# Two up-projection slabs without the shift, added back as a bias, and a last down-projection by tile and half tile with its own final norm

### Which function is being tuned?

```python
def ada_rmsnorm(x, g, shift, scale):
    return rmsnorm(x, g) * (1.0 + scale[:, None, :]) + shift[:, None, :]

def swiglu_ffn(h, w_in, w_out):
    gate, up = jnp.split(h @ w_in, 2, axis=-1)
    return (jax.nn.silu(gate) * up) @ w_out

def reference(x, c, w_mod, b_mod, ...):
    c_act = jax.nn.silu(c)
    mod = c_act @ w_mod[l] + b_mod[l]                           # (B, 9D)
    sh1, sc1, gt1, sh2, sc2, gt2, sh3, sc3, gt3 = jnp.split(mod, 9, axis=-1)
    h = ada_rmsnorm(x, g_ffn1[l], sh1, sc1)
    x = x + 0.5 * gt1[:, None, :] * swiglu_ffn(h, w_ffn1_in[l], w_ffn1_out[l])
    h = ada_rmsnorm(x, g_mix[l], sh2, sc2)
    x = x + gt2[:, None, :] * mixer(h)        # convolution half, recurrent half, projection
    h = ada_rmsnorm(x, g_ffn2[l], sh3, sc3)
    x = x + 0.5 * gt3[:, None, :] * swiglu_ffn(h, w_ffn2_in[l], w_ffn2_out[l])
    f_shift, f_scale = jnp.split(c_act @ w_fmod + b_fmod, 2, axis=-1)
    return ada_rmsnorm(x, g_final, f_shift, f_scale)
```

### Which lines change?

At the start: the 8 scale rows go to activation buffers instead of slab slots, the first two slabs (NB = 2) are issued once scale rows 1 and 3 are reduced, the second tile follows without waiting for the shift, and then the shift rows. `first_in` multiplies the two slabs with tiles that are scaled but not shifted (`h0`), multiplies the same slabs with the shift vector as a single column, and adds that as a bias in the SiLU and in the product after it. The shifted tiles (`B`) are made later, for columns 2 to 21. The store of the two slabs waits for the last shift row. At the end: in the last pair, `plain_out` runs for the first tile whole, then for each half (256 columns) of the second, reading the down weights each time, and each is followed by its own `final`. Three entries of `MIX` move.

```diff
+NB = 2
+W0 = 1
 SHARE = (7, 3)
 DMA_LOAD = 1.05
-MIX = [[(2, 4), (2, 16), (3, 2)], [(3, 8), (3, 18), (4, 7)], [(4, 10), (4, 20), (5, 7)], [(5, 14), (5, 17), (6, 11)]]
+MIX = [[(2, 4), (2, 16), (3, 2)], [(3, 3), (3, 18), (4, 1)], [(4, 10), (4, 20), (5, 6)], [(5, 14), (5, 17), (6, 11)]]
...
+                dma("SP", lambda b=b: b.ap, lambda s=src: s, D_SLAB, slot_sem(b), [], [b],
+                    prio=P.prio, after=() if early else (afters[q],) + tuple(paced[-2:-1]), lat=DMA_LAT if early else 6.0,
+                    sync=early)
...
-        mods(M_SC1, [None] * 8, True)
+        mods(M_SC1, [None] * 8, (vecs.lw,))
         gs_op(M_SC1, V_G1)
         P.prio = -20
-        sh1_last = mods(M_SH1, [None] * 8, True)
+        sh1_last = mods(M_SH1, [None] * 8, (mod_ops[M_SC1 + 5],))
+        sh16 = fixed("sh16", [128, 8], BF16)
+        cp(lambda: sh16.ap, lambda: modv[M_SH1].ap, [modv[M_SH1]], [sh16], dur=0.17)
...
+        def first_in(h0, H, slabs, shift):
+
+
+            got, bias_bank = [], bank_("bias")
+            for t2 in range(2):
+                for j, slab in enumerate(slabs):
+                    pair = []
+                    for e in range(2):
+                        bank = bank_("gu"[e])
+                        for kc in range(8):
+                            op = mms(bank, [(up_block(slab, kc, e), lambda t2=t2, kc=kc: h0[t2][kc].ap)], [slab, h0[t2][kc]], first=(kc == 0), last=(kc == 7),
+                                     prio=-5, hold=[bias_bank] if not got and e == 0 and kc == 0 else [])
+                        pair.append(bank)
+                    got.append((t2, j, pair, op))
+            n = 2 * len(slabs)
+            bank = bias_bank
+            for j, slab in enumerate(slabs):
+                for e in range(2):
+                    mms(bank, [(up_block(slab, kc, e), lambda kc=kc: shift.ap[:, kc:kc + 1]) for kc in range(8)], [slab, shift], cols=256,
+                        sub=slice(2 * j + e, 2 * j + e + 1), prio=-6)
+            b = new(1, "bias")
+            v = lambda i: b.ap.bitcast(F32)[:, i:i + 1]
+            cp(lambda: b.ap.bitcast(F32)[:, 0:n], lambda: bank.ap[:, 0:n], [bank], [b], dur=0.2)
+            P.ops[-1].prio = -6
+            ops = [None] * len(slabs)
+            for t2, j, (bg, bu), op in got:
+                hf, hk = divmod(j, HK)
+                s = new(2, "sg")
+                A("ACT", 0.69, lambda s=s, bg=bg, j=j: (lambda o, i, c: (lambda h: [h.activation(out=o, in_=i, func=AF.Silu, bias=c, scale=1.0)]))(s.ap, bg.ap, v(2 * j)),
+                  [bg, b], [s], tset=(SILU,), prio=250)
+                hd, hd_ap = H[2 * hf + t2][hk]
+                A("DVE", 0.75, lambda s=s, bu=bu, j=j, o=hd_ap: (lambda o, i, c, a: (lambda h: [h.scalar_tensor_tensor(
+                    out=o, in0=i, scalar=c, in1=a, op0=ALU.add, op1=ALU.mult)]))(o(), bu.ap, v(2 * j + 1), s.ap), [bu, b, s], [hd], prio=250)
+                ops[j] = op
+            return ops
...
-        def plain_out(H, slabs, fc, xs, g):
+        def plain_out(H, slabs, fc, xs, g, t2s=(0, 1), cs=slice(0, T)):
             ops = []
-            loaded = [xs[t2][fc].lw for t2 in range(2)]
-            for t2 in range(2):
+            n = cs.stop - cs.start
+            loaded = {t2: xs[t2][fc].lw for t2 in t2s}
+            for t2 in t2s:
                 for e in range(2):
                     bank = bank_("o")
                     for s, (k0, k1) in enumerate(KG):
                         nk = k1 - k0
                         w = lambda hf, i, s=s, nk=nk, e=e: (lambda: slabs[s].ap[:, 128 * ((hf if e == 0 else 3 - hf) * nk + i):][:, 0:128])
                         hs_ = [H[2 * hf + t2].q[s] for hf in range(2)]
-                        op = mms(bank, [(w(hf, k - k0), H[2 * hf + t2][k][1]) for hf in range(2) for k in range(k0, k1)],
-                                 [slabs[s]] + hs_, first=(s == 0), last=(s == 2), after=(loaded[t2], ins_[-1][-1]))
-                    add_out(bank, xs[t2][fc], e, 2 * fc + e, g)
+                        rhs = lambda hf, k, t2=t2: (lambda: H[2 * hf + t2][k][1]()[:, cs])
+                        op = mms(bank, [(w(hf, k - k0), rhs(hf, k)) for hf in range(2) for k in range(k0, k1)],
+                                 [slabs[s]] + hs_, first=(s == 0), last=(s == 2), after=(loaded[t2], ins_[-1][-1]), cols=n, sub=slice(0, n))
+                    add_out(bank, xs[t2][fc], e, 2 * fc + e, g, n)
                 ops.append(op)
...
-        def add_out(bank, x, e, f, g):
-            v = lambda: x.ap[:, T * e:T * e + T]
-            stt(v, lambda: bank.ap, g.ap[:, f:f + 1], v, ALU.mult, ALU.add, [bank, g], [x], prio=250)
+        def add_out(bank, x, e, f, g, n=T):
+            v = lambda: x.ap[:, n * e:n * e + n]
+            stt(v, lambda: bank.ap[:, 0:n], g.ap[:, f:f + 1], v, ALU.mult, ALU.add, [bank, g], [x], dur=0.11 + n / 800, prio=250)
+
+        def final(xs, t, cs, q):
+            w = cs.stop - cs.start
+            scaled(xs, stats(xs, 310, w), 310, w)
+            for f in range(4):
+                b = xs[f]
+                for e in range(2):
+                    fc = 2 * f + e
+                    o = lambda b=b, e=e: b.ap[:, w * e:w * e + w]
+                    act(o, o, AF.Identity, [modv[M_SHF], gs[M_SCF]], [b], dur=0.14 + w / 780, bias=modv[M_SHF].ap[:, fc:fc + 1],
+                        scale=gs[M_SCF].ap[:, fc:fc + 1], prio=310,
+                        alt=v_ts(o, o, gs[M_SCF].ap[:, fc:fc + 1], ALU.mult, modv[M_SHF].ap[:, fc:fc + 1], ALU.add, dur=tt_us(w) - 0.24 * w / T))
+                d = VB(ap=two_(dr(y_d, t * 4 + f))[:, :, cs])
+                dma(q, lambda d=d: d.ap, lambda b=b: two_(b.ap), 4 * w / T * D_CHUNK / 2, slot_sem(b, q), [b], [d])
...
-                xs = [load_x(src, t, prio=-26 if t == 0 else -15, after=[None if t == 0 else sh1_last] * 4) for t in tiles]
-                x1_loads = [b.lw for b in xs[1]]
-                keep_x = True
-                r_ = []
+                xs = [load_x(src, tiles[0], prio=-26)]
+                for j in range(NB):
+                    firsts.append(cast_slab(wi, j, sync=(mod_ops[M_SC1 + W0 + 2 * j],), after=casts[-1:], lat=DMA_LAT, prio=-21))
+                    casts.append(firsts[-1].lw)
+                xs.append(load_x(src, tiles[1], prio=-22))
+                for b in xs[1]:
+                    wait_for(b.lw, mod_ops[M_SC1 + 4])
+                h0 = [[], []]
+                later = []
                 for t2 in range(2):
                     pr_ = -23 if t2 == 0 else 300
                     r = stats(xs[t2], pr_)
@@ -941,9 +1000,16 @@
                         x, (b, o) = xs[t2][f // 2], to[t2][f]
                         tt(lambda n_=n_: n_.ap, lambda x=x, f=f: x.ap[:, T * (f % 2):T * (f % 2) + T], lambda r=r: r.ap, ALU.mult, [x, r], [n_], prio=pr_)
                         i = (lambda n_=n_: n_.ap)
-                        act(o, i, AF.Identity, [n_, modv[msh], gs[msc]], [b], dur=0.8, bias=modv[msh].ap[:, f:f + 1],
-                            scale=gs[msc].ap[:, f:f + 1], prio=pr_,
-                            alt=v_ts(o, i, gs[msc].ap[:, f:f + 1], ALU.mult, modv[msh].ap[:, f:f + 1], ALU.add))
+                        h_ = new(1, "h0")
+                        z = lambda h_=h_: h_.ap
+                        act(z, i, AF.Copy, [n_, gs[msc]], [h_], dur=0.8, scale=gs[msc].ap[:, f:f + 1], prio=pr_,
+                            alt=v_ts(z, i, gs[msc].ap[:, f:f + 1], ALU.mult))
+                        h0[t2].append(h_)
+                        later.append((o, i, b, n_, f, t2))
+                for o, i, b, n_, f, t2 in later:
+                    act(o, i, AF.Identity, [n_, modv[msh], gs[msc]], [b], dur=0.8, bias=modv[msh].ap[:, f:f + 1],
+                        scale=gs[msc].ap[:, f:f + 1], prio=-4 + t2,
+                        alt=v_ts(o, i, gs[msc].ap[:, f:f + 1], ALU.mult, modv[msh].ap[:, f:f + 1], ALU.add))
...
-                    early = s == 0 and j < 8
-                    sync = ()
-                    if s == 0 and j < 2:
-                        sync = (mod_ops[M_SH1 + 2 * j],)
-                    elif s == 0 and 1 < j < 10:
-                        sync = (casts[j - 2],)
+                    if s == 0 and j < NB:
+                        if j == 0:
+                            ins += first_in(h0, H, firsts, sh16)
+                        keep_in(wi, j, firsts[j], after=(sh1_last,))
+                        continue
+                    sync = (casts[j - 2],) if s == 0 and NB < j < 10 else (mod_ops[M_SH1 + 4],) if s == 0 and j == NB else ()
                     slab = cast_slab(wi, j, sync=sync, after=casts[-1:], lat=DMA_LAT if s == 0 and j < 10 else 6.0)
                     casts.append(slab.lw)
-                    if early and j % 2:
-                        wait_for(x1_loads[j // 2], casts[max(0, j - 3)])
-                    op = plain_in(B, H, slab, j, split=(s == 0 and j == 0))
+                    op = plain_in(B, H, slab, j)
                     keep_in(wi, j, slab)
...
```

(97 more changed lines are left out.)

### What did one profiled run look like?

One profiled execution on the slowest core, in us unless ns is written; L12 is line 12 of the kernel. 1 busy time (PEld: TensorE's weight loads), 2 busy tenths in 40 slices (PEclk: granted clock), 3 DMA queues, 4 the chain that ended last, 5 costly groups with the idle time before them and its releaser, 6 DMA issues.

```text
span 2308.5 us, 33828 instructions; the slowest of 8 cores (2276.0 to 2308.5 us)
## 1 busy us (share of the span) xinstructions
PE 2169.6 (94%) x10192; PEld 997.2 (43%) x10192; DVE 1486.6 (64%) x2281; ACT 1099.6 (48%) x1531; POOL 181.7 (8%) x342
## 2 busy tenths in 40 slices
PE   2699999999999999999999999998999999999995
PEld 0244444444434544344544444543444544444442
DVE  6224468757848886659923468895878885557533
ACT  2213234335726775528521556562666872436412
POOL 0000100000000030000221000021000030000000
PEclk9899999999999999999999999999999999999998
DMA  9799868969998899974899984588953569727621
GB/s 265 162 208 240 213 191 223 287 193 272 256 274 232 209 281 283 300 263 152 214 227 284 246 231 112 181 224 250 297 180 77 190 198 283 262 92 214 226 75 73
DMA packets 176114, 498.59 MB, mean 216 GB/s; under 512 B 51520, under 2 KB 51648, under 8 KB 175936
## 3 DMA queue, kind: packets, MB, share of 16 engines
q1 hardware_dynamic: 144672, 395.99, 57.3%
q0 software_dynamic: 31264, 100.42, 19.2%
HBM read 414.81 MB, written 127.40 MB: 235 GB/s over the span
## 4 chain that ended last, share of the span: by engine, by line
PE 78%; DMA 8%; DVE 6%; issue 3%; ACT 3%; SPq 1%; DVEq 0%; POOL 0%; ACTq 0%; POOLq 0%
PE ps L542 78%; DMA sb_slab<-b_w1i 4%; DVE sb_gp L522 3%; DMA sb_slab<-w1i 2%; ACT sb_gp L500 2%; DVE sb_gp L518 2%; SPq L549 1%; DMA sb_slab<-b_dcw 1%; ACT L500 1%; DMA sb_slab<-wmod 1%; DMA sb_slab<-b_wout 1%; DMA sb_gp<-x 0%; DVE sb_gp L1114 0%; DMA yseq<-sb_gp 0%; DVE sb_gp L528 0%
## 5 line engine op out<-in xcount | busy, mean ns | idle before, releaser
L542 PE MATMUL ps<-sb_gp,sb_slab 128*128 128x512 bf16 x8752 | 1940.8, 382 | 75.3 <-DVE sb_gp L508 25.3
L542 PEld LDWEIGHTS ps<-sb_gp,sb_slab 128*128 128x128 bf16 x8752 | 857.9, 98 | 1122.6 <-issue 119.2
L522 DVE TENSOR_TENSOR sb_gp<-ps,sb_gp 128x512 f32<-128x512 f32 (+1 forms) x616 | 419.7, 689 | 371.0 <-PE ps L542 273.8
L500 ACT ACTIVATE sb_gp<-ps 128x512 f32<-128x512 f32 (+2 forms) x556 | 323.1, 590 | 612.4 <-PE ps L542 599.8
L522 DVE TENSOR_TENSOR sb_gp<-sb_gp 128x1024 f32<-128x1024 f32 (+3 forms) x596 | 517.5, 893 | 102.4 <-ACT sb_gp L500 94.4
L500 ACT ACTIVATE sb_gp<-sb_gp 128x1024 f32<-128x1024 f32 (+1 forms) x340 | 312.5, 928 | 312.9 <-DVE sb_gp L522 175.1
L518 DVE SCALAR_TENSOR_TENSOR sb_gp<-ps,sb_gth,sb_gp 128x512 f32<-128x512 f32 x128 | 95.6, 747 | 169.9 <-PE ps L542 169.6
L500 ACT ACTIVATE sb_gp<-sb_gp,sb_modv,sb_gs 128x512 bf16<-128x512 f32 (+1 forms) x202 | 156.5, 807 | 54.3 <-DVE sb_gp L522 27.2
L542 PE MATMUL ps<-sb_gp 128*128 128x512 bf16 x704 | 164.2, 379 | 5.5 <-DVE sb_gp L518 2.9
L500 ACT ACT_TABLE_LOAD x96 | 123.2, 1283 | 85.2 <-PE ps L542 73.8
L542 PEld LDWEIGHTS ps<-sb_gp 128*128 128x128 bf16 x704 | 68.1, 98 | 90.5 <-issue 12.0
(11 more groups left out here) (59 smaller groups left out, 549.2 us busy)
## 6 DMA issues: line engine op xcount, KB each, us to landing
sb_gp<-xmid SPq DMA_DIRECT2D x128, 512.0 KB, 12.6
sb_gp<-wmod SPq DMA_DIRECT2D x72, 512.0 KB, 10.8
sb_slab<-b_w1i SPq DMA_DIRECT2D x66, 512.0 KB, 8.8
sb_slab<-b_w2i SPq DMA_DIRECT2D x66, 512.0 KB, 6.0
xmid<-sb_gp POOLq DMA_DIRECT2D x64, 512.0 KB, 8.3
sb_gp<-x SPq DMA_DIRECT2D x56, 512.0 KB, 15.2
sb_slab<-b_w1i SPq DMA_DIRECT2D x44, 384.0 KB, 10.8
sb_slab<-b_w2i SPq DMA_DIRECT2D x44, 384.0 KB, 4.8
```

The source lines that it names most:

```text
L500: return A("ACT", dur, lambda: (lambda o, i: (lambda h: [h.activation(out=o, in_=i, func=func, bias=bias, scale=scale)]))(out(), in_()), r ...
L522: return A("DVE", dur, lambda: (lambda o, a, b: (lambda h: [h.tensor_tensor(out=o, in0=a, in1=b, op=op)]))(out(), in0(), in1()), reads, wr ...
L542: return [h.matmul(o, lhsT=l, rhs=r, start=(first and i == 0), stop=(last and i == n - 1), skip_group_check=more) for i, (l, r) in enumera ...
```

### How fast was the old version?

| | us |
|---|---|
| median of 3 runs | 2308.74 (2303.78 to 2309.36) |
| the profiled execution, its own time | 2310.08 |
| its span on the slowest core, 7 | 2308.5 (cores 2276.0 to 2308.5) |
| TensorE busy | 2169.6 (94%) |
| VectorE busy | 1486.6 (64%) |
| ScalarE busy | 1099.6 (48%) |
| chain that ended last | TensorE 78%, DMA 8%, VectorE 6%, issue 3%, ScalarE 3% |
| mean transfer rate | 216 GB/s |

### What was predicted before the run?

The prediction took waiting at the start and the norm at the end to bound the kernel, with TensorE busy between. 2308.7 - 17 (start) - 4 (end), moved events zero, gave 2288 us, 2274 to 2303 in 8 cases of 10.

### Faster or slower?

About level: a run takes 0.46% less time than it did.

| | before | after |
|---|---|---|
| median of 7 runs, us | 2305.64 (2300.91 to 2309.36) | 2295.36 (2287.73 to 2332.16) |
| ratio | | 0.9954, interval 0.9933 to 0.9974 |
| profiled execution, its own time | 2310.08 | 2298.21 |
| its span, slowest core | 2308.5 (core 7) | 2296.7 (core 3) |
| mean span of the 8 cores | 2293.3 | 2276.2 |

The change makes the kernel 0.46% faster, 10 us. In the one profiled execution of each, the mean core gains more, 17 us.

A forecast was written before the change was run, and what follows sets the result against it.

The forecast's parts named there:

- The end: Last down-projection and norm: 12 us won by half tiles, less 5 us for narrower matmuls and 3 us of waits, net 4.
- The mechanism: At the end, add, squares, statistics, scaling and store for half a tile take 13 to 14 us, so 12 us go.
- the price: Last down-projection: 352 matmuls of 256 columns at 0.125 us replace 176 of 512 at 0.22, 44 against 39 us, 5 more.
- The 9 us after the last ScalarE operation: End of the span: ScalarE ends at 2299.7 us, the span at 2308.5; about 9 us are the output's transfer.
- The start: First feed-forward: two slabs started with scale alone win 23 us, 6 come back as waits for slabs, 17 us net.
- The first half: Start: full pace from near 62 us, so 216 matmuls instead of 112 by 95.4 us, which is 23 us.
- The second half: First feed-forward: a slab's transfers take 7.4 us, its matmuls 7.0, with no loaded stock; 6 us return as waits for slabs.
- The moved mixer events: Three moved places of mixer events: counted as zero, give or take 5 us.
- The way to a slower kernel: Transfers bind start and end: the start's whole gain is given back, half passes stall 15 us, ending near 2316; slower 0.08.
- the second place: The norm at the end; in the slower case its two half passes stall on weights for 15 us.

### Why was the prediction right, and where its terms were wrong?

The kernel was forecast at 2288 us, 21 us under before; it takes 2295.4, 10 us under. Faster, and inside the range of 2274 to 2303. The main cause of the measured gain is the new end: alone it takes the time from 2307.46 to 2299.86 us (ratio 0.9974) and the mean of the cores 8.2 us down. The rest comes from the new start and the three moved mixer events together, and from neither by itself. It is some 7 us in the mean of the cores (2284.0 us with the new end alone, 2277.1 with the whole change, in different comparisons); in the time of the slowest core the two intervals, 0.9962 to 0.9986 and 0.9933 to 0.9974, overlap. The new start alone makes the kernel 0.32% slower, and with the new end but the old events the kernel is level with before (1.0009).

**The end, forecast at 4 us net (12 won, 5 for narrower matmuls, 3 for weights read again).** The mechanism held. The tail behind the last weight product fell from 26.2 to 17.2 us, 9 us where 12 had been expected. The step that was mis-sized is the price. It took 0.125 us for a matmul of 256 columns from the convolution's matmuls, whose total busy time holds starts further apart too; 515 of those 576 start 0.11 us after the one before. In the last down-projection 154 of them took 16.98 us, 0.110 each, and one of 512 takes 0.22, so the price was 0 and not 5 us. The Trainium skill (TensorE: Matmul & The Clock Gate, "Wait — 56ns, not 53.3ns?") gives columns by 2.4 GHz plus about 2.5 ns for back-to-back matmuls at the full clock. By that, 256 columns would take 0.109 us, an estimate from the page's figure; this trace agrees. The weights read three times cost 0.96 us of waits on the slowest core and 1.2 in the mean of the cores, not 3 us: the transfers rose to 280 GB/s and kept up. So the end was worth 8 to 9 us in the mean of the cores instead of 4.

**The 9 us after the last ScalarE operation, read as the output's transfer.** This step was wrong. They are 8.8 us before and 8.2 after, though the last transfers are half as large. Before, the last transfer was issued at 2299.8 us and the 8 output transfers took at most 5.0 us to land. From 2300.2 us on, SyncE works through a list of waits, one for each semaphore that a transfer of the program used (`for smh, v in stores.items()` at the end of the program). The line on them before, with the first and last start in us:

```profile
L1331 SPq EVENT_SEMAPHORE  x129: 17/17/17, 2300.2 to 2308.3; - x129
```

and after:

```profile
L1402 SPq EVENT_SEMAPHORE  x133: 17/17/17, 2289.3 to 2296.4; - x133
```

They start 0.05 us apart where nothing holds them, which makes 6 to 7 us, and some 5 us of it come behind the last landing. Only what stands ahead of them was halved, from 17.4 to 8.9 us. That is why 12 us became 9. Whether fewer waits at the end would win back part of these 5 us was not tried.

**The start, 23 us won and 6 given back as waits for slabs, 17 net.** The first half held: by 100 us some 90 more weight matmuls had run than before in the mean of the cores (94 on the two slowest cores, 220 against 126), 90 x 0.216 = 19 us. The second half failed, in kind and in size. From 60 us to the start of the second pair of tiles TensorE waited for no slab. It waited for VectorE, which empties the accumulators and stood instead before the first of 8 rows of gate weights: TensorE paused 9.7 us in the mean of the cores where before it had no pause at all. Two things made that wait. VectorE came to the first row 3.0 us after the row's transfer was issued, where before it came 16.2 us after; and the row took 17.2 us to land, where before it took 10.9. The first is 13 us and the second 6, so the smaller distance in the new order is the larger part. Why the order came out so is not shown. On the slowest core the pauses were 7.0 us, and after each of its two pauses the granted clock, which stays at 1.00 from 100 us to this point in the kernel before, fell to 0.50, the lower of its two levels, for some 3 us, which cost some 3 us of work in all. When the second pair began, 7 us were left in the mean of the cores, not 17.

With the reductions of the rows placed later and four rows in flight instead of two, VectorE's wait for the first row went, but the next tile of x took 30.7 us to land instead of 14.0, ScalarE stood before it, and the pauses were 10.6 us. With 2 rows loaded instead of 8 the wait for the first row stayed (pauses 9.1 us). Both together left 7.3 us. So 7 to 11 us of the gain are stopped in every one of them by a load that VectorE or ScalarE comes to before it has landed. That the transfers are full cannot be all of it: the DMA share was 1.0 from 120 to 220 us in the kernel before too, without a pause. It differed from 60 to 120 us, 0.8 before (core 7) and 1.05 or more after (core 3), which may be why the first row lands 6 us later; this is not shown.

**The moved mixer events, counted as zero, give or take 5 us.** This is the step that failed outright. With the new start and the old events the stretch from the second pair to the last weight product is 1979.5 us, with the moved ones 1965.0: 14.5 us. With the old start the same move makes the kernel slower instead, by some 23 us in the mean of the cores. The new start by itself costs 13 to 15 us behind the first feed-forward (1981.1 us against 1966.0, and 1979.5 against 1966.9 with the new end), mostly in short waits of TensorE between 1000 and 2000 us, and the moved events bring just that back. The prediction took the rest of the program for fixed; it is laid out anew by the scheduler from modelled times.

**The total.** In the mean of the cores: 7 us from the start, 1 us from the stretch behind it with its events, 9 us from the tail, 17 in all, in one profiled execution of each. That this lies so near the 21 us forecast is in part luck: the start gave 10 us less than its term and the end 4 to 5 more, and a loss of 13 to 15 us that the prediction did not have was made good by an event move that it had counted as zero. The metric is the slowest core, and it gained 10 us over 7 runs and 12 in the profiled pair. The difference between the mean and the slowest core varies with the execution; what sets it was not tried.

**The way to a slower kernel** that was named, full transfers at both places, did not come: the second place has none of it, the first gave back 12 us of 19. The real way to a slower kernel was the order behind the new start, which alone made it 0.32% slower.

### What carries over to other kernels?

Where a program orders its own instructions from modelled times, an edit at the front changes the order of everything behind it. Here that was worth from 15 us better to 49 us worse, more than the 7 to 9 us that either edit is worth in place, so time each edit with the old and the new order, and compare the stretches and not the total alone. An early start of the matmuls uses up the lead of the loads: ask which load then stands first in the order of each engine that has to empty the accumulators, and how long after its issue the engine comes to it (3.0 us here, where the landing took 17.2). The end of a program, where nothing can follow and nothing reorders, kept what it won; but look there at what the last microseconds are before they are called a transfer.

### What did the runs show of the hardware?

- Matmuls of 256 columns run back to back at 0.110 us on bf16, with a weight load of 0.098 us for each beside them (15.15 us of weight loads in a window of 17 us), and TensorE had no idle time in it.
- A transfer of 512 KB took 13.8 to 26.2 us to land while the DMA share stood at 1.0, and 2.6 to 5.0 us for the last 8 output transfers of the kernel before. The order had been made with 6 us.
- Semaphore waits that had nothing left to wait for started 0.05 us apart on SyncE, so that 129 of them in a row are 6 us at the end of the kernel.
- TensorE's granted clock was 1.00 from 65 us up to the pause of 4.0 us at 158 us (core 3). Soon after TensorE had started again it fell to 0.50, the lower of its two levels, and within 4 us it was back at 1.00; after the next pause it fell again. In 3 us at the lower level 8 matmuls ran, at the upper 16 (window in us, its length, busy time and count of PE, PEld, DVE, ACT, POOL, granted clock, DMA share, GB/s):

```profile
163.50:166.50 3.00, 3.00 (x8) 1.06 (x7) 0.96 (x1) 0.00 (x0) 0.00 (x0) 0.50 1.03 250
167.00:170.00 3.00, 3.00 (x16) 1.37 (x14) 0.57 (x2) 0.60 (x1) 0.26 (x1) 1.00 1.08 309
214.60:217.60 3.00, 3.00 (x8) 1.06 (x7) 1.40 (x4) 0.32 (x1) 0.00 (x0) 0.50 0.99 331
```
